# Sending the last 64 tokens of an expert layer through the gathered path, two picks side by side

### Which function is being tuned?

```python
q = (tb @ w_pq).reshape(PEER_BLOCK, PEER_HEADS, 2, PEER_HALF)
s = jnp.einsum('thcd,ckd->thck', q, sub_keys).astype(jnp.float32)
s_top, i_top = lax.top_k(s, PEER_TOPK)
cand_s = (s_top[:, :, 0, :, None] + s_top[:, :, 1, None, :]).reshape(...)
best_s, pos = lax.top_k(cand_s, PEER_TOPK)
idx = jnp.take_along_axis(cand_i, pos, axis=-1)
gate = jax.nn.softmax(best_s, axis=-1)
act = jax.nn.gelu(jnp.einsum('thkd,td->thk', peer_u[idx], tb), approximate=False)
return jnp.einsum('thk,thkd->td', gate * act, peer_v[idx])
```

### What does the change do?

The 64 sample tokens go to the gathered path. Their 128 picks are spread over 128 partitions: partition p holds picks 0 to 63 of token p, partition 64 + p picks 64 to 127 of the same token, so the tail needs 64 gathers, 448 instead of 384 in all and 14 a turn instead of 12. The dense part keeps 640 tokens, as two chunks of 320 columns. `route` builds the lists of the tail by matmuls that write 64 partitions each, and its dense loop has five whole tiles in place of five and a half; `queries` transposes the tail twice into both halves of the partitions; the two half sums of a token are added by two accumulating matmuls at the end. Three small tables move into memory that was free. The core of the diff:

```diff
...
 GTOK = GT * P
-DTOK = T - GTOK
-DCHUNKS = [(0, 384), (384, 320)]
 BLOCK = 64
+DTOK = T - GTOK - BLOCK
+DCHUNKS = [(0, 320), (320, 320)]
 PICKS = PHEADS * TOPK
+TAIL_PICKS = PICKS // 2
...
+                def sum_tail_picks():
+
+                    pe.wait_ge(idx_ready.sem, idx_ready.at(GT))
+                    for half in range(2):
+                        to = slice(BLOCK * half, BLOCK * half + BLOCK)
+                        a = TAIL_PICKS * half
+                        for x in range(2):
+                            pe.wait_ge(terms_ready.sem, terms_ready.at(x + 1, GT))
+                            for n in range(TK):
+                                nc.tensor.matmul(bank[4][to, 0:TAIL_PICKS], (wide_ident[:, 0:BLOCK], const["ident"][:, 0:BLOCK])[x],
+                                                 terms[x][:, P * n + a:P * n + a + TAIL_PICKS],
+                                                 start=(x == 0 and n == 0), stop=(x == 1 and n == TK - 1))
+                    pe.wait_ge(tail_picked.sem, 1)
+                    for half in range(2):
+                        to = slice(BLOCK * half, BLOCK * half + BLOCK)
+                        a = TAIL_PICKS * half
+                        mm = nc.tensor.matmul(bank[4][to, P:P + TAIL_PICKS], const["ident"][:, 0:BLOCK], gate[:, a:a + TAIL_PICKS],
+                                              start=True, stop=True)
+                    mm.then_inc(summed.sem, 1)
+
...
+                sum_tail_picks()
+                pe.wait_ge(idx_ready.sem, idx_ready.at(PICKED))
+                with pe.Fori(0, LAST + 1) as i:
                     turn_picks(i)
-                    products(i, ROWS)
-                turn_picks(DENSE)
-                products(DENSE, LAST_ROWS)
+                    products(i)
...
+                def take_tail():
+                    v.wait_ge(summed.sem, summed.at(PICKED))
+                    nc.vector.tensor_copy(gate_of[:, GT, 0:TAIL_PICKS], bank[4][:, P:P + TAIL_PICKS])
+                    nc.vector.tensor_copy(idx[:, GT, 0:TAIL_PICKS], bank[4][:, 0:TAIL_PICKS]).then_inc(idx_ready.sem, 1)
...
+                search_sums(0, 0, gate_of[:, 0, :], [])
+                for i in range(1, GT):
+                    search_sums(i, i, gate_of[:, i, :], [(summed, i)])
+                    take_indices(i - 1)
+                search_sums(GT, TAIL, gate[:, :], [(summed, GT)]).then_inc(tail_picked.sem, 1)
+                take_indices(GT - 1)
+                search_sums(PICKED, GT, gate[:, :], [(summed, PICKED)]).then_inc(picked.sem, 1)
+                take_tail()
+                with v.Fori(0, LAST) as i:
+                    search_sums(i + (PICKED + 1), i + (GT + 1), gate[:, :], [(turned, turned.at(1, i))]).then_inc(picked.sem, 1)
+                    make_onehots(i)
+                make_onehots(LAST)
...
+                pe.wait_ge(s_taken.sem, s_taken.at(len(PARTS), OUTS_Q - 1))
+                for k in range(KT):
+                    for half in (0, BLOCK):
+                        to = bank[2 * GT + k // 4][half:half + BLOCK, P * (k % 4):P * (k % 4) + P]
+                        nc.tensor.matmul(to, tail[0][:, k, :].bitcast(F32), const["ident"][:, :], start=True, stop=False)
+                        mm = nc.tensor.matmul(to, tail[1][:, k, :].bitcast(F32), const["ident"][:, :], start=False, stop=True)
+                mm.then_inc(turned.sem, 1)
...
-    R = GT * PICKS
+    R = GT * PICKS + TAIL_PICKS
     PER = R // TURNS
     OPS = 2 * PER
...
                     low("u", 3, turn)
+                    gather(n + 2)
                     low("v", 2, turn)
-                    gather(n + 2)
+                    gather(n + 3)
                     if not last:
                         low("u", 0, turn + 1)
-                    gather(n + 3)
+                    gather(n + 4)
                     low("v", 3, turn)
-                    gather(n + 4)
-                    gather(n + 5)
-                    for m in range(3):
-                        gather(n + 6 + m)
+                    for m in range(5, 9):
+                        gather(n + m)
                     if not last:
                         low("u", 1, turn + 1)
+                    gather(n + 9)
+                    gather(n + 10)
+                    if not last:
                         low("u", 2, turn + 1)
-                    for m in range(3):
-                        gather(n + 9 + m)
+                    for m in range(11, PER):
+                        gather(n + m)
...
-                        mm = nc.tensor.transpose(bank[k][:, P * g:P * g + P], xg[:, g, P * k:P * k + P], const["ident"][:, :])
+                        nc.tensor.transpose(bank[k][:, P * g:P * g + P], xg[:, g, P * k:P * k + P], const["ident"][:, :])
+                    for half in (0, BLOCK):
+                        mm = nc.tensor.matmul(bank[k][:, GTOK:GTOK + BLOCK], xg[:, GT, P * k:P * k + P], const["ident"][:, half:half + BLOCK],
+                                              start=(half == 0), stop=(half != 0))
...
-                        if 2 * s % 4 != 3:
-                            gather_step(OPS * turn + 3 * (2 * s // 4) + 2 * s % 4)
+                        gather_step(OPS * turn + 7 * (2 * s // 8) + 2 * s % 8)
                         if not ahead:
                             low(q)
-                        if (2 * s + 1) % 4 != 3:
-                            gather_step(OPS * turn + 3 * ((2 * s + 1) // 4) + (2 * s + 1) % 4)
+                        if (2 * s + 1) % 8 != 7:
+                            gather_step(OPS * turn + 7 * ((2 * s + 1) // 8) + (2 * s + 1) % 8)
                     if turn == 0:
                         v.wait_ge(h_loaded.sem, h_loaded.at(KT))
                     for o in range(O):
                         add(turn, o)
-                        if o % 4 != 3:
-                            gather_step(OPS * turn + PER + 3 * (o // 4) + o % 4)
+                        if o % 8 != 7:
+                            gather_step(OPS * turn + PER + 7 * (o // 8) + o % 8)
...
+                    nc.vector.tensor_tensor(hd[:, k, DTOK:], hd[:, k, DTOK:], bank[k][:, GTOK:GTOK + BLOCK], ALU.add)
...
```

More of the change, by code:

```diff
@@ L2246, in route @@
     ROWS = P // PICK
-    LAST_ROWS = SAMPLE // PICK
     HALF_ROWS = BLOCK // PICK
-    LAST = NC - 1
-    DENSE = LAST - GT
+    TAIL = NC - 1
+    PICKED = GT + 1
+    LAST = DTOK // P - 1
     with Phase(nc) as ctx:
@@ L2278, in route @@
         terms_ready, picked = signal("key_terms_ready", 2), signal("gates_picked")
+        tail_picked = signal("tail_gates_picked")
         summed, idx_ready = signal("indices_summed"), signal("indices_ready")
@@ L2295, in _, with store @@
                 sp.dma_start(wide_ident[:, :], d["ident_wide"]).then_inc(once.sem, 16)
-                def store(i, rows):
-                    for r in range(rows // HALF_ROWS):
+                def store(i):
+                    for r in range(ROWS // HALF_ROWS):
                         sp.wait_ge(gout.sem, i * ROWS + (r + 1) * HALF_ROWS + 1)
@@ L2301, in store @@
                                      G[r][:, :, :].rearrange("i (j x) n -> i j (x n)", x=2)).then_inc(stored[r].sem, 16)
[L2302 to L2306, removed]
+                with sp.Fori(0, LAST) as i:
+                    store(i)
+                store(LAST)
+                for r in range(P // BLOCK):
+                    sp.wait_ge(stored[r].sem, stored[r].at(1, LAST))
             @block.tensor
@@ L2319, in sum_picks @@
                     mm.then_inc(summed.sem, 1)
+                def sum_tail_picks():
[16 more added lines that the diff above has]
+                    mm.then_inc(summed.sem, 1)
                 def turn_picks(i):
                     for x in range(2):
-                        pe.wait_ge(terms_ready.sem, terms_ready.at(x + 1, i + GT))
+                        pe.wait_ge(terms_ready.sem, terms_ready.at(x + 1, i + PICKED))
                         for n in range(TK):
@@ L2329, in turn_picks, with products @@
                     nc.tensor.transpose(bank[4][:, 0:P], gate[:, :], const["ident"][:, :]).then_inc(turned.sem, 1)
-                def products(i, rows):
-                    for w in range(rows):
+                def products(i):
+                    for w in range(ROWS):
                         pe.wait_ge(weighted.sem, weighted.at(w + 1, i))
@@ L2340, in _ @@
                     sum_picks(i)
-                pe.wait_ge(idx_ready.sem, idx_ready.at(GT))
-                with pe.Fori(0, DENSE) as i:
+                sum_tail_picks()
+                pe.wait_ge(idx_ready.sem, idx_ready.at(PICKED))
+                with pe.Fori(0, LAST + 1) as i:
                     turn_picks(i)
-                    products(i, ROWS)
-                turn_picks(DENSE)
-                products(DENSE, LAST_ROWS)
+                    products(i)
             @block.scalar
@@ L2361, in take_picks, with take_gates @@
```

(66 more changed lines are left out.)

### Where does the old version spend its time?

The page is one execution under the profiler, slowest core; times in us unless marked ns, Lnnn a source line. Parts: engine busy times, 40 slices in busy tenths (PEclk is TensorE's granted clock), DMA queues, the critical chain, the costliest instruction groups (busy, mean ns, idle before and its releaser), DMA issues. The chain is left out here.

```text
span 5047.2 us, 74579 instructions
## 1 busy us (share of the span) xinstructions
PE 4459.3 (88%) x28093; PEld 4264.0 (84%) x28093; DVE 3165.6 (63%) x6526; ACT 1560.4 (31%) x2997; POOL 1860.2 (37%) x1043
## 2 busy tenths in 40 slices
PE   7899999986886998799857779999999999999996
PEld 4888888886776998499747779999999999999996
DVE  3455555554666332236799957777777777777776
ACT  2333333332332221122226533323333333333332
POOL 0222222211221320131025545555555555555552
PEclk9899999988998999899978889999999999999998
DMA  4111111112322313221005578888788878878885
GB/s 149 53 40 40 40 40 40 40 28 68 81 70 66 149 55 136 93 70 42 15 15 152 159 258 292 289 287 291 280 290 288 292 278 286 291 282 286 284 290 186
DMA packets 296749, 806.48 MB, mean 160 GB/s; under 512 B 26111, under 2 KB 165807, under 8 KB 244399
## 3 DMA queue, kind: packets, MB, share of 16 engines
q1 hardware_dynamic: 222766, 354.19, 22.3%
q0 software_dynamic: 55296, 402.68, 22.0%
q10 hardware_dynamic: 18432, 46.15, 2.6%
HBM read 720.17 MB, written 82.77 MB: 159 GB/s over the span
## 5 line engine op out<-in xcount | busy, mean ns | idle before, releaser
L127 PE MATMUL psum_banks<-f_dense_hi,exp_u_hi 128*128 128x384 f32 (+1 forms) x2048 | 669.8, 327 | 73.5 <-POOL exp_u_lo L2791 55.6
L2800 POOL DMA_INDIRECT residual<-in_peer_rows,pick_index x384 | 498.1, 1297 | 589.0 <-DVE psum_banks L3012 529.9
L127 PE MATMUL psum_banks<-exp_hidden_hi,exp_v_hi 128*128 128x384 f32 (+1 forms) x2048 | 662.4, 323 | 4.3 <-issue 2.8
L129 PE MATMUL psum_banks<-f_dense_hi,exp_u_lo 128*128 128x384 f32 (+1 forms) x2048 | 665.9, 325 | 0.0
L128 PE MATMUL psum_banks<-f_dense_lo,exp_u_hi 128*128 128x384 f32 (+1 forms) x2048 | 665.2, 325 | 0.0
L129 PE MATMUL psum_banks<-exp_hidden_hi,exp_v_lo 128*128 128x384 f32 (+1 forms) x2048 | 662.5, 324 | 0.0
L3000 DVE CUSTOM_DVE_ANT_0 residual<-residual,f_rows 128x1024 f32<-128x1024 f32 x384 | 620.9, 1617 | 64.5 <-DMA residual<-in_peer_rows,pick_index 63.7
L128 PE MATMUL psum_banks<-exp_hidden_lo,exp_v_hi 128*128 128x384 f32 (+1 forms) x2048 | 661.2, 323 | 0.0
L3012 DVE SCALAR_TENSOR_TENSOR psum_banks<-residual,exp_coefs,psum_banks 128x1024 f32<-128x1024 f32 x381 | 487.7, 1280 | 0.0
L127 PEld LDWEIGHTS psum_banks<-f_dense_hi,exp_u_hi 128*128 128x128 f32 x2048 | 389.2, 190 | 83.9 <-issue 36.9
L2791 POOL TENSOR_TENSOR exp_v_lo<-exp_stage,exp_v_hi 128x1024 fp32r<-128x1024 f32 x128 | 323.4, 2527 | 262.6 <-ACT exp_v_hi L2898 262.0
(11 more groups left out here) (482 smaller groups left out, 10026.4 us busy)
## 6 DMA issues: line engine op xcount, KB each, us to landing
exp_stage<-in_peer_u SPq DMA_DIRECT2D x128, 512.0 KB, 5.6
exp_stage<-in_peer_v SPq DMA_DIRECT2D x128, 512.0 KB, 4.2
expert_gates<-route_gates SPq DMA_DIRECT2D x11, 4096.0 KB, 15.9
exp_gates<-expert_gates ACTq DMA_DIRECT2D x64, 384.0 KB, 4.7
exp_gates<-expert_gates ACTq DMA_DIRECT2D x64, 320.0 KB, 6.8
dn_w<-in_w_dn SPq DMA_DIRECT2D x32, 512.0 KB, 3.7
ssd_w<-in_w_ssm SPq DMA_DIRECT2D x20, 512.0 KB, 4.8
ssd_row_decay<-gate_rows SPq DMA_DIRECT2D x16, 576.0 KB, 13.8
```

Source lines behind the costliest of these rows:

```text
L127: nc.tensor.matmul(out, w[0], x[0], start=start, stop=False)
L129: return nc.tensor.matmul(out, w[1], x[0], start=False, stop=stop)
L2800: nc.gpsimd.indirect_dma_start(slot[:, n % SLOTS, :, :].rearrange("p x n -> p (x n)"), None, d["peer_rows"], bass.IndirectOffsetOnAxis(ap= ...
```

### What were the times without the change?

| what | value |
|---|---|
| measured time, median of 3 (lowest to highest) | 5039.47 us (5034.86 to 5046.4) |
| the profiled execution | 5048.99 us, span 5047.2 us |
| TensorE matmuls (PE) | 4459.3 us, 88% |
| TensorE weight loads (PEld, overlap PE) | 4264.0 us, 84% |
| VectorE (DVE) | 3165.6 us, 63% |
| GpSimd (POOL) | 1860.2 us, 37% |
| ScalarE (ACT) | 1560.4 us, 31% |
| mean granted TensorE clock | 0.939 |

### Faster or slower?

The kernel now needs 1.0% more time.

The changed kernel takes 5,095.35 us (median of 4, 5,067.54 to 5,108.07); the kernel before took 5,039.09 us beside it. The ratio is 1.0103, with a 95% interval of 1.0055 to 1.015: it is slower by 1.0%, outside the range and on the other side of what was forecast. The profiled execution, of 5,067.54 us, is the fastest of the four, so what is read from its trace is rather too small; it also happened to reach the changed code 17 us sooner than the one of before (the last low part of a query weight starts at 2,450.1 us and not at 2,467.1); traces are compared from there on.

A forecast was written before the change was run, and what follows sets the result against it. TensorE was taken as the bound of the expert stage, with VectorE and DMA close behind. 96 us saved in the turns and 19 ahead, less 12 for the tail, made 103 us: 4,935 us, range 4,865 to 5,010.

The forecast's parts named there:

- TensorE is the bound: Expert stage: TensorE busy 491 of 500 us; narrower matmuls alone take a turn from 63.5 to 58.5 us, 160 us in all.
- the forecast of 60.5: Expert stage, 32 turns: a turn of about 60.5 us, 3 us less than before, 96 us in all.
- the two added gathers cost 2 us a turn: Expert stage: added gathers bring VectorE to 53 us, DMA to some 57; with more waiting, a turn takes 60.5, not 58.5.
- The rival in the prediction: Expert stage: late gathers, 57 us of DMA need 65 a turn, kernel about 5,080 us; slower by over 0.2%: 0.09.
- The part ahead of the expert stage and the end: Ahead: half a tile of gates less saves about 19 us; tail's sums, transposes and last adds cost 12 us.

### Why was the prediction wrong?

The forecast was 4,935 us, 103 us less than before; the kernel takes 5,095, 56 more. **The main cause: with narrower chunks a turn waits less for TensorE's matmuls and more for two things that stood close behind them. One is the slices of u and v, which pass through two staging buffers one after another in the dense phase: with a third buffer, and the same gathers, bytes and VectorE work, the changed kernel takes 4,998 us, 0.7% less than the kernel before. The other, of the same size, is VectorE: with dots and accumulations over half of their columns it takes 4,995 us.** With slices and VectorE's work both halved it takes 4,919 us, a little less than the forecast, so the two together are about as large as the miss, though half slices also take bytes off the DMA engines.

1. *The step that failed most: TensorE is the bound, so 384 matmuls of 320 columns give back 5 us a turn, and the other 2 us stay idle.* The spacing was right: 0.147 us in the changed kernel as well. The idle time was not: TensorE had 44 us of it in 1,880 before, 126 with the narrow chunks and the 12 gathers of before, and 179 in the changed kernel, which is 1.5, 4.2 and 6.2 us a turn. So with 12 gathers a turn fell by only 1.2 us, from 63.7 to 62.5, and of the 4.9 us by which a turn came out above the forecast of 60.5, this step is 4: 2.7 us of it are idle time, the rest fits the lower clock of point 5. The prediction had added up what each resource does over a whole turn; it had not followed the slices through the dense phase, where six have to be loaded and split while two buffers hold them. From the start of the first low part to the end of the sixth that takes 27 us on average, before the change, with 12 gathers and after it alike. The phase's 192 matmuls take 30.9 us by their spacing before and 28.2 with the narrow chunks: the room went from 4 us to 1.

   TensorE's waits for the low part of u grew from 24.7 to 67.0 us with the 12 gathers of before, 1.4 us of a turn; its waits for VectorE's adds grew from 1.2 to 22.6 us, 0.7 us of a turn. That the slices are the larger part of this step is read from these waits; a third buffer with 12 gathers was not run.

   The Trainium skill ("Perfetto Trace Analysis", section "Optimization Strategy") says that the same gap, repeating on the engine that should be saturated, can mean too few buffers for the next tile. The trace agrees: the gap before the u slice came 37 times in 1,880 us, and a third buffer took it from 60.7 to 15.8 us.

2. *A step of the wrong size: the two added gathers cost 2 us a turn, as three resources come close to each other and VectorE waits more for gathered rows.* They cost 2.9 us in the profiled executions: 65.4 us a turn with 14 gathers against 62.5 with 12. By the ratios of all executions it is more, 2.15 points or some 108 us, 3.4 us a turn if all of it falls there. The wait that grew is TensorE's for VectorE: 53.1 us for adds, with 12 gathers 22.6, and 46.5 us for low parts of dense products, with 12 gathers 17.7. Its wait for u slices did not grow (60.7 us, with 12 gathers 67.0), although the median landing of a slice went from 4.5 to 5.5 us and ScalarE, which makes the high parts of slices and of dense products in one queue, waited 264 us for slices in place of 133. VectorE's wait for gathered rows did grow over the kernel before, from 61 to 105 us; but with the third buffer it was 178 us in a faster kernel.

3. *The rival in the prediction, 5,080 us because the DMA share can't be kept above 0.87,* came near in time and share (0.86, 65.4 us a turn) but not in its reason; that its time came near is luck. With a third buffer the share rose to 0.88 and the kernel got faster. Taking 2.1 MB a turn off the slices gave 4,971 us, taking 7.3 MB off the gathers 4,951 us: the gain doesn't go by the sum of bytes.

4. *The part ahead of the expert stage and the end, put at 19 us saved and 12 us spent:* right in sign, too small by 10 us. No row stood behind the 12 us; ahead of the stage the kernel gained 18.6 us, the tail's sums and transposes included, and the end cost 1.4 us.

5. *Not in the sum: TensorE's granted clock, which fell as its idle time grew.* TensorE waited 2.21 us until 3,669.90 us. The matmuls from 3,670.15 to 3,670.74 start 0.15 us apart, then the next ones do this (timeline of TensorE: start, us):

```profile
3670.74 0.46 PE L130 MATMUL psum_banks<-f_dense_hi,exp_u_lo 128*128 128x320 f32 x1
3670.99 0.47 PE L128 MATMUL psum_banks<-f_dense_hi,exp_u_hi 128*128 128x320 f32 x1
3671.26 0.47 PE L129 MATMUL psum_banks<-f_dense_lo,exp_u_hi 128*128 128x320 f32 x1
...
3674.18 0.32 PE L128 MATMUL psum_banks<-f_dense_hi,exp_u_hi 128*128 128x320 f32 x1
3674.33 0.31 PE L129 MATMUL psum_banks<-f_dense_lo,exp_u_hi 128*128 128x320 f32 x1
```

   320 columns in 0.27 us is the lower clock level of 1.2 GHz; the granted clock of the stretch from 3,670.74 to 3,674.18 is 0.51. Its thirteen intervals took 3.44 us, 1.5 us more than at 0.147. Over the 1,880 us the granted clock was 0.99 before, 0.98 with 12 gathers and 0.96 after the change. An estimate from this: three hundredths of a turn of 65 us are up to 2 us of it, as much as the whole loss per turn; how much of this another wait would have covered was not tried.

What stays open: with slices and VectorE's work both halved a turn still takes 60.7 us, where 58.5 to 60 had been expected. TensorE then still waits 35 us for adds, and ScalarE 156 us for slices, in 1,880 us. Which of these holds the rest was not tried. The order in which gathers are woven into the queues was not varied by itself.

### What carries over to other kernels?

Before a busy engine is given less work, work out for each phase of a turn, not for the whole turn, what the next limit is: how many loads have to pass, through how many buffers, with the landing time under load. Shares of 76% (VectorE) and 81% (the DMA engines) over a turn hid a phase in which a two-buffer chain of 27 us stood beside 28 us of matmuls. Work moved from a full engine to engines that seem to have room also moves the transfers: first see whose data will land later, and what stands behind it in the same queue.

### What did the runs show of the hardware?

A dot on VectorE, which reads two operands from SBUF, takes 1.21 us at its shortest and 1.49 us on average in the changed kernel: it stands still while GpSimd runs a subtraction on SBUF. In the trace a dot and an accumulation (VectorE), and the subtractions beside them (GpSimd):

```profile
3607.00 2.99 DVE L3042 CUSTOM_DVE_ANT_0 residual<-residual,f_rows 128x1024 f32<-128x1024 f32 x1
...
3656.86 1.28 DVE L3054 SCALAR_TENSOR_TENSOR psum_banks<-residual,psum_banks 128x1024 f32<-128x1024 f32 x1
```

```profile
3606.50 2.39 POOL L2828 TENSOR_TENSOR exp_v_lo<-exp_stage,exp_v_hi 128x1024 fp32r<-128x1024 f32 x1
...
3656.71 2.42 POOL L2828 TENSOR_TENSOR exp_u_lo<-exp_stage,exp_u_hi 128x1024 fp32r<-128x1024 f32 x1
```

The dot ends 1.10 us after the subtraction does (3,609.99 and 3,608.89). The accumulation, whose second operand and result are in PSUM, keeps 1.28 us, the average of all, inside a subtraction. The Trainium skill ("SBUF — State Buffer", section "Who interferes with whom") says that a VectorE instruction with two SBUF inputs and a GpSimd instruction that reads SBUF exclude each other, the later one waiting to the end; the trace agrees, and 14 dots a turn at 0.28 us above the shortest make it about 4 us of VectorE's turn.
